# Two-block model on one core: how the rows of the last two expert blocks reach the output

**Profiler page.** How to read it: one execution, slowest core, us unless ns; L and a number is a source line. 1 busy time by engine, 2 the same in 40 slices (tenths; PEclk the granted TensorE clock), 3 DMA queues, 4 the chain that set the end, 5 groups by cost and what they waited for, 6 DMA issues and landing times. The chain is left out here.

```text
span 1961.1 us, 23708 instructions
## 1 busy us (share of the span) xinstructions
PE 1835.9 (94%) x8301; PEld 1332.2 (68%) x8301; DVE 1407.9 (72%) x2115; ACT 1031.0 (53%) x1597; POOL 100.4 (5%) x98
## 2 busy tenths in 40 slices
PE   7998999999999999999999988897899999999994
PEld 6887777777888777777755445554788666665662
DVE  5988555455698855546657976425999998999993
ACT  5644555444564455544532112203888877778871
POOL 1000000000000000000003201000000100000001
PEclk9999999999999999999999989998999999999997
DMA  7544444345554444434555422233999999999993
GB/s 236 172 140 145 135 129 119 119 120 178 168 172 141 147 132 121 126 119 143 173 161 159 130 87 96 86 111 118 363 380 375 388 415 408 416 417 416 415 405 110
DMA packets 134229, 411.33 MB, mean 210 GB/s; under 512 B 16316, under 2 KB 18108, under 8 KB 107232
## 3 DMA queue, kind: packets, MB, share of 16 engines
q1 hardware_dynamic: 128912, 405.47, 58.8%
q0 software_dynamic: 5200, 4.36, 0.8%
HBM read 406.55 MB, written 12.66 MB: 214 GB/s over the span
## 5 line engine op out<-in xcount | busy, mean ns | idle before, releaser
L1248 DVE TENSOR_TENSOR w_lo<-w_raw,w_hi 128x1024 fp32r<-128x1024 f32 x344 | 413.3, 1217 | 246.2 <-ACT w_hi L2235 226.0
L2235 ACT CAST w_hi<-w_raw 128x1024 fp32r<-128x1024 f32 x266 | 277.5, 1047 | 165.8 <-PE bank L713 156.9
L711 PE MATMUL bank<-w_hi,h_hi 128*128 128x512 f32 x800 | 326.7, 408 | 14.4 <-DVE w_lo L1248 13.7
L713 PE MATMUL bank<-w_hi,h_lo 128*128 128x512 f32 x800 | 315.2, 394 | 0.0
L712 PE MATMUL bank<-w_lo,h_hi 128*128 128x512 f32 x800 | 314.8, 393 | 0.0
L711 PEld LDWEIGHTS bank<-w_hi,h_hi 128*128 128x128 f32 x800 | 151.8, 190 | 51.0 <-issue 14.2
L713 PEld LDWEIGHTS bank<-w_hi,h_lo 128*128 128x128 f32 x800 | 152.0, 190 | 33.7
L2406 ACT ACTIVATE r<-bank,small 128x256 f32<-128x256 f32 (+1 forms) x152 | 63.9, 425 | 205.9 <-DVE small L1251 205.9
L712 PEld LDWEIGHTS bank<-w_lo,h_hi 128*128 128x128 f32 x800 | 152.4, 191 | 28.9
L762 PE MATMUL bank<-w_raw,h_all 128*128 128x512 f32 (+1 forms) x320 | 142.4, 601 | 1.1 <-DVE h_all L1248 1.1
L1248 DVE TENSOR_TENSOR w_lo<-r,w_hi 128x1024 fp32r<-128x1024 f32 x106 | 125.1, 1217 | 0.2 <-ACT w_hi L2532 0.2
(11 more groups left out here) (421 smaller groups left out, 3464.2 us busy)
## 6 DMA issues: line engine op xcount, KB each, us to landing
w_raw<-in_w_in SPq DMA_DIRECT2D x236, 512.0 KB, 3.7
r<-in_w_gate SPq DMA_DIRECT2D x70, 1024.0 KB, 7.3
w_raw<-in_w_down SPq DMA_DIRECT2D x70, 1024.0 KB, 7.3
r<-in_w_up SPq DMA_DIRECT2D x35, 1024.0 KB, 9.4
w_raw<-in_w_up SPq DMA_DIRECT2D x35, 1024.0 KB, 9.0
w_raw<-in_w_proj SPq DMA_DIRECT2D x48, 512.0 KB, 3.7
w_raw<-in_w_out SPq DMA_DIRECT2D x24, 512.0 KB, 4.1
w_raw<-in_w_mem_kv SPq DMA_DIRECT2D x8, 512.0 KB, 4.6
```

The lines of the kernel that those rows point to most:

```text
L711: e.matmul(out_, sh, mh, start=first, stop=False, skip_group_check=shared)
L713: return e.matmul(out_, sl, mh, start=False, stop=last, skip_group_check=shared)
L1248: o.did(v.tensor_tensor(out_, a, b, op), sem, value)
L2235: a.copy(halves(n)[0], raw_of(n)).then_inc(w_hi, 1)
```

**Starting point.**

- median of 3 runs: 1963.55 us
- the profiled execution: 1963.26 us, span 1961.1 us
- PE (TensorE) busy: 1835.9 us (94%)
- DVE (VectorE) busy: 1407.9 us (72%)
- ACT (ScalarE) busy: 1031.0 us (53%)
- POOL (GpSimd) busy: 100.4 us (5%)
- HBM read: 406.55 MB, 214 GB/s over the span

**Task.**

```python
def hier_moe(h, w_group, b_group, w_expert, b_expert, w_gate, w_up, w_down):
    ...
    combine = jnp.sum(jax.nn.one_hot(global_i, N_EXPERTS, dtype=F32) * top_w[..., None], axis=1)
    out = jnp.zeros(hf.shape, F32)
    for e in range(N_EXPERTS):
        hid = jax.nn.silu(t @ w_gate[e]) * (t @ w_up[e])
        out = out + combine[:, e:e + 1] * (hid @ w_down[e]).astype(F32)
    return out.reshape(bsz, seq, d).astype(h.dtype)

def hybrid_layer(x, ...):
    ...
    x = x + hier_moe(rms_norm_2(x, g_ffn), w_group, b_group, w_expert, b_expert, w_gate, w_up, w_down)
    return x
```

**Modification.**

- The indirect loads of the tokens' rows no longer follow the last store. They are issued behind the store of the third block from the end, go to other places in SBUF (`own_rows`), and rows of the last two blocks are not stored to y_rows at all. The last 64 rows of y_rows are set to zero early, behind the first block's store.
- The rows of the last two blocks are instead added by products: VectorE builds, for each of the two blocks and each half of the tokens, a 128 x 64 matrix of routing weights (token by slot, zero elsewhere) while block 2 runs; TensorE turns it at block 3; and four banks sum `last_weights` times `y_out` over both blocks. VectorE adds these banks to x.
- The high and low parts of the last block's two halved down units, which came up to 6 units ahead, are made at step 8 of the last block.
- ScalarE evicts both halves of the last block's rows; the output is written in four parts of 128 x 512.

```diff
@@ -550,7 +551,12 @@
         def halves_due(u):
-            return range(*(min(halved_before[u + i] + LOOK, len(halved_units)) for i in range(2)))
+            due = range(*(min(halved_before[u + i] + LOOK, len(halved_units)) for i in range(2)))
+            x, i = step_of(u)
+            if x < BLOCKS - 1:
+                return due
+            at_last = range(halved_before[first_unit(BLOCKS)], len(halved_units))
+            return [n for n in due if n not in at_last] + list(at_last if (x, i) == (BLOCKS - 1, 8) else ())
@@ -590,6 +596,13 @@
         gate_t, hid_whole = ([over_tile(f"{n}{i}", FF // 2, "r0", i * FF + j * FF // 2, F32)[:, :] for i in range(2)] for j, n in enumerate(("gate_t", "hid_whole")))
         gate_silu_t = [h[:, 0:FF // 2] for h in hid]
+
+        last_blocks = (BLOCKS - 2, BLOCKS - 1)
+        last_by_token = scratch[1][:, 0:2 * P].rearrange("p (w t s) -> p w t s", w=2, t=T)
+        of_last = scratch[1][:, 2 * P:3 * P].rearrange("p (t s) -> p t s", t=T)
+        last_mask = scratch[1][:, 3 * P:4 * P].rearrange("p (w s) -> p w s", w=2)
+        last_weights = scratch[0][0:P // 2, :].rearrange("p (w t s) -> p w t s", w=2, t=T)
+        own_rows = [[R[3][:, 0:D], R[3][:, D:2 * D]], [R[2][:, D:2 * D], R[0][:, D:2 * D]]]
@@ -1160,6 +1173,22 @@
                         if x and i == (2 if x < BLOCKS else 0):
                             turn_hidden(x - 1)
+                        if (x, i) == (3, 0):
+                            e.wait_ge(last_in, 1)
+                            b, bank = take(misc, ("last",))
+                            for w in range(2):
+                                for t in range(T):
+                                    c = (2 * w + t) * P
+                                    done_last = e.transpose(bank[0:P // 2, c:c + P], last_by_token[:, w, t, :], ident)
+                            done_last.then_inc(full[b], 1)
+                        if x == BLOCKS and i == 0:
+                            await_drained(("last",))
+                            ends = Banks([0, 1, 7, 5])
+                            for n in range(2):
+                                await_drained(("down", last_blocks[0], n))
+                                for t in range(T):
+                                    _, bank_end = take(ends, ("end", t, n))
+                                    e.matmul(bank_end[:, :], last_weights[:, 0, t, :], y_out[last_blocks[0] % 2][0:P // 2, n * CH:(n + 1) * CH], start=True, stop=False)
                         if x < BLOCKS and i in (0, 4):
@@ -1207,6 +1236,12 @@
                                 e.wait_ge(slots_ready, 2)
                             select(1, f)
+                for n in range(2):
+                    await_drained(("down", last_blocks[1], n))
+                    for t in range(T):
+                        b = acc[("end", t, n)][0]
+                        e.matmul(banks[b][:, :], last_weights[:, 1, t, :], y_out[last_blocks[1] % 2][0:P // 2, n * CH:(n + 1) * CH],
+                                 start=False, stop=True).then_inc(ends_summed, 1)
@@ -2043,6 +2078,21 @@
                 tt(row_i, before, beyond, ADD, rows_ready)
                 ts(position_i, position, -1.0, None, ADD, sem=own_rows_ready)
+
+            def last_rows():
+
+                places = counting[:, LAST_START[-1]:SLOTS]
+                for w, x in enumerate(last_blocks):
+                    ts(last_mask[:, w, :], places, offset_all[:, x:x + 1], None, ALU.is_gt)
+                o.prev()
+                tt(last_mask[:, 0, :], last_mask[:, 0, :], last_mask[:, 1, :], SUB)
+                for t in range(T):
+                    ts(of_last[:, t, :], places, position[:, t:t + 1], top1[:, t:t + 1], ALU.is_equal, MUL)
+                    ts(last_by_token[:, 1, t, :], places, position[:, T + t:T + t + 1], top2[:, t:t + 1], ALU.is_equal, MUL)
+                o.prev()
+                tt(of_last, of_last, last_by_token[:, 1, :, :], ADD)
+                o.prev()
+                tt(last_by_token, of_last.unsqueeze(1).to_broadcast([P, 2, T, P // 2]), last_mask.unsqueeze(2).to_broadcast([P, 2, T, P // 2]), MUL, last_in)
@@ -2149,16 +2199,24 @@
                         if (x, i) == (1, 5):
                             next(weighing)
-                b, n = acc[("down", BLOCKS - 1, 1)]
-                v.wait_ge(m_used, N_UNITS)
-                v.wait_ge(scattered[(BLOCKS - 1) % 2], 16 * ((BLOCKS - 1) // 2))
-                o.did(v.tensor_copy(y_out[(BLOCKS - 1) % 2][0:P // 2, CH:D], banks[b][0:P // 2, :]), drained[b], n)
+                        if (x, i) == (2, 5):
+                            o.prev()
+                            last_rows()
+                        if (x, i) == (3, 5):
+                            b, n, bank = await_full(("last",))
+                            o.did(v.tensor_copy(last_weights.rearrange("p w t s -> p (w t s)"), bank[0:P // 2, :]), drained[b], n)
                 for t in range(T):
                     v.wait_ge(in_y[t], 32)
-                    yt = R[2 + t][:, :].rearrange("p (c d) -> p c d", c=2)
-                    stt(x3[:, t, :], yt[:, 0, :], top1[:, t:t + 1], x3[:, t, :], MUL, ADD)
+                    stt(x3[:, t, :], own_rows[t][0], top1[:, t:t + 1], x3[:, t, :], MUL, ADD)
                     o.prev()
-                    stt(x3[:, t, :], yt[:, 1, :], top2[:, t:t + 1], x3[:, t, :], MUL, ADD, x_final)
+                    stt(x3[:, t, :], own_rows[t][1], top2[:, t:t + 1], x3[:, t, :], MUL, ADD)
+                o.prev()
+                for n in range(2):
+                    for t in range(T):
+                        v.wait_ge(ends_summed, n * T + t + 1)
+                        bank = banks[acc[("end", t, n)][0]]
+                        cols = slice(n * CH, (n + 1) * CH)
+                        tt(x3[:, t, cols], x3[:, t, cols], bank[:, :], ADD, x_final)
@@ -2611,10 +2669,11 @@
                             softmax(lg)
                             softmax(top2)
-                b, n = acc[("down", BLOCKS - 1, 0)]
                 a.wait_ge(m_used, N_UNITS)
                 a.wait_ge(scattered[(BLOCKS - 1) % 2], 16 * ((BLOCKS - 1) // 2))
-                a.copy(y_out[(BLOCKS - 1) % 2][0:P // 2, 0:CH], banks[b][0:P // 2, :]).then_inc(drained[b], 1)
+                for n in range(2):
+                    b, _ = acc[("down", BLOCKS - 1, n)]
+                    a.copy(y_out[(BLOCKS - 1) % 2][0:P // 2, n * CH:(n + 1) * CH], banks[b][0:P // 2, :]).then_inc(drained[b], 1)
@@ -2729,14 +2788,20 @@
             def moe():
                 norm_root()
-                for x in range(BLOCKS):
+                for x in range(last_blocks[0]):
                     store_rows(x)
+                    if x == 0:
+                        g.wait_ge(scattered[0], 16)
+                        o.did(g.memset(own_rows[0][0][0:P // 2, :], 0.0))
+                        o.prev()
+                        g.dma_start(d["y_rows"][LAST_START[-1]:SLOTS, :], own_rows[0][0][0:P // 2, :]).then_inc(rows_cleared, 16)
+                        g.wait_ge(rows_cleared, 16)
                 g.wait_ge(own_rows_ready, 1)
                 for i in range(2):
-                    g.wait_ge(scattered[i], 16 * ((BLOCKS + 1 - i) // 2))
+                    g.wait_ge(scattered[i], 16 * ((last_blocks[0] + 1 - i) // 2))
                 for t in range(T):
                     for c in range(2):
-                        g.indirect_dma_start(R[2 + t][:, c * D:(c + 1) * D], None, d["y_rows"][:, :],
+                        g.indirect_dma_start(own_rows[t][c], None, d["y_rows"][:, :],
                                              bass.IndirectOffsetOnAxis(ap=position_i[:, c * T + t:c * T + t + 1], axis=0),
@@ -2902,10 +2967,11 @@
                 for j in range(2):
                     load_down(x - 1, j, False)
-            for t in range(T):
-                s.wait_ge(x_final, t + 1)
-                s.dma_start(out[t * P:(t + 1) * P, :], x3[:, t, :]).then_inc(stored, 16)
-            s.wait_ge(stored, 16 * T)
+            for n in range(2):
+                for t in range(T):
+                    s.wait_ge(x_final, n * T + t + 1)
+                    s.dma_start(out[t * P:(t + 1) * P, n * CH:(n + 1) * CH], x3[:, t, n * CH:(n + 1) * CH]).then_inc(stored, 16)
+            s.wait_ge(stored, 32 * T)
```

More of the change, by code:

```diff
@@ L268, in build @@
         order_in, order_ready, in_blocks, hid_hi_made, hid_product, hid_halves, hid_done = (sem(n) for n in ("order_in", "order_ready", "in_blocks", "hid_hi_made", "hid_product", "hid_halves", "hid_done"))
+        last_in, rows_cleared, ends_summed = (sem(n) for n in ("last_in", "rows_cleared", "ends_summed"))
         starts_ready, rows_ready, own_rows_ready, window_hi, window_lo = (sem(n) for n in ("starts_ready", "rows_ready", "own_rows_ready", "window_hi_made", "window_lo_made"))
```

**Predicted.** Two waits at the kernel's end were taken to bound it: the tail gives 13 us, the blocked order 3.5, new work costs 0.6. Sum 16 us, so 1947.5 us, between 1943.5 and 1952.5.

**Effect.** Run time went down by 0.69%.

The kernel after the change took 1951.88 us (median of 4 runs, 1948.6 to 1952.94) against 1963.43 us before: ratio 0.9931, 95% interval 0.9916 to 0.9946. So it is faster by some 9 to 12 us; 1947.5 us was forecast.

What follows compares the result with a forecast made beforehand.

Steps and rivals of the forecast that it cites:

- the tail: Behind the last product: 19.9 us before, to become 7 us (four additions about 4 us, store 3.0 us), 13 fewer.
- The four products with weights behind the last block: After the last product: four weight products, of which two show, about 0.9 us.
- The second-last block's four products with weights: Products ahead of the last block's down products; the prediction's sum had no term for them.
- The last block's halves made later: Last two blocks: TensorE's 6.00 us wait for hid_part_lo goes, last block's product about 1929 against 1934.47; counted 3.5 us.
- the slower way: Masks stall weight loads, early y_rows loads delay last down loads 5 us or more, TensorE's clock falls: 1969 us; slower 0.03.
- Competition of the early loads with the last weight load: Near the end: early loads from y_rows compete with the last down load and take back perhaps 2 us.
- Masks on VectorE and four transposes: New work: masks at block 2, about 2 us in VectorE's gaps, and four transposes on busy TensorE: 0.6 us.
- the likeliest case: Whole kernel: 1947.5 us expected; faster by over 0.2% given 0.95.

**Why the prediction was right in the time and half wrong in its sum.**

The kernel took 1951.88 us in place of 1963.43. The main cause of the gain is the tail: the round trip of the last blocks' rows through DRAM no longer lies behind the last product. From the last block's eviction to the end the kernel took 19.93 us before and 7.56 us after. With the products with weights alone the tail was 7.50 us; with the later halves alone it stayed 20.01 us. So that part alone makes it.

- **The tail, forecast at 7 us after and 13 us saved.** The mechanism held, and 7.56 us and 12.4 us came out. That the size came so near is luck. The forecast named two evictions, 0.9 us of products and one addition, 2.7 us in all, and called them about 4 us; then 3.0 us for the store. Measured are 0.63 us from the eviction's start to the first product, 3.70 us of products, 0.69 us of the last addition and 2.5 us to the end. Products that took far more made up for an eviction that hid beside them, a shorter store and the part of the 4 us that no term explains.
- **The four products with weights behind the last block, priced so that two show at 0.9 us.** This step failed: all four show, and each costs twice as much. The price fits a row of eight matmul records read as eight products; it holds four, as an fp32 product leaves two records. Four products take 3.70 us at full clock, 0.93 us each. The Trainium skill, "FP8 and Floating Point Precision", section "TensorE Precision Notes", has true fp32 making four passes through the array. The trace agrees: 0.93 us against 0.23 us between the fp32r products of 512 columns beside them.
- **The second-last block's four products with weights, put at nothing.** This step failed too. They stand on TensorE ahead of the last block's down products, and the sum has no term for them. With the products with weights alone, the last block's halves made ahead as before, the stretch from the third-last block's store to the last eviction grew from 29.63 to 33.68 us: 1.7 us ahead of the second-last block's halved products, 2.3 us from the four products behind them.
- **The last block's halves made later, counted as 3.5 us.** The mechanism held and its gain was lost behind it. The wait of 6.00 us went, and the last block's hidden rows were ready 18.5 us behind the third-last block's store in place of 22.9, 4.4 us earlier. Later halves alone shortened the stretch ahead of the last eviction by 4.2 us, and beside the products with weights by 2.4 and 3.9 us in two profiles (33.68 to 31.26 and 29.75). But against the kernel before the changed kernel's stretch is 1.6 us longer in one profile and 0.1 us in the other. In place of the old wait came one of 2.46 us, ahead of the four products that need the second-last block's eviction; the clock fell from 1.00 to 0.50 as those products ran, and they and the whole down products behind them took 6.38 and 5.98 us in place of 3.70 and 3.65, 5.0 us more.
- **The clock, named only in the slower way, behind loads pushed back by 5 us or more.** A wait of 2.46 us, 2.64 us in a second profile, was enough. With nine spare products of 512 columns in that wait the clock stayed at 1.00 and the stretch took 26.1 us in place of 31.26; a repeat of that pair gave 26.0 against 29.75 us. The times show it less clearly: medians of 1952.0 against 1955.89 us in the repeat, with intervals that touch, and no difference in the first ratios to the kernel before (0.9929 and 0.9931), as executions differ by more upstream. The kernel before had the fall too, in its wait of 6.00 us; removing that wait gave back 1.9 us of halved products, which the forecast doesn't name either.
- **Competition of the early loads with the last weight load, perhaps 2 us.** Right: from issue to use that load took 6.5 us against 5.1 us before, and 5.0 us when the rows were loaded behind it. What was missed is that these 1.5 us lengthen the very wait in which the clock is lost; with the rows loaded late TensorE waited 0.91 us and its next products ran at full speed.
- **Masks on VectorE and four transposes, 0.6 us.** Seen, in about that size. Counted from the first block's store, the fourth block's store comes 0.8 to 1.4 us later than before in the six profiles of kernels that make the weights, and within 0.02 us of it in the kernel that doesn't. How much of it is left at the end can't be told: at the third-last block's store the six lie between 0.07 us earlier and 5.7 us later than before, as executions drift apart on the way.

The forecast's 16 us is what the change gives when the clock is kept up, by spare products in the wait or by later loads of the rows: 15.9 to 16.05 us less than before from the third-last block's store to the end. It comes out by terms that offset one another, as told above, so this is in part luck. The change as it was made gives 10.7 and 12.3 us in its two profiles; most of the difference is the clock. The time of 1951.88 us lies within the range given, but the likeliest case was 4.4 us too low, and when timed again 8.4 us.

The Trainium skill, "TensorE: Matmul & The Clock Gate", section "HAM oscillation — how this bites in real kernels", tells of a kernel whose TensorE waits for a DMA slice after slice and starts each next slice at the throttled clock, and advises ordering the work so that TensorE stays warm. The trace agrees in kind, with a wait of 2.46 us that hangs on a weight load and PEclk at 0.50 behind it, though here the first 0.8 us of the products still ran at 1.00. Two small edits kept the clock up: spare products in the wait, or loads of the rows held back so that they don't lengthen it.

**What to carry to other kernels.**

Rows that are produced last need not make the trip that all earlier rows make: adding the last blocks by products in place of a store, a load and an addition took 12.4 us of 19.9 off the end, while all other rows travelled in the shadow of the last blocks. When a wait on the path is removed, look for the next one behind it and for the clock in it: here hidden rows that were ready 4.4 us earlier gained nothing, as 5.0 us went to products at half clock. And compare distances from a common mark in the traces when executions differ by more upstream than the change moves.

**What the runs showed of the hardware.**

The clock fell while TensorE was already working again: in the change it was 1.00 through a wait of 2.46 us and fell to 0.50 about 0.8 us into the fp32 products behind it. It then stayed at 0.50 for about 10 us (1929.2 to 1939.4) of products without a gap in one execution and for about 7 us (1929.9 to 1936.8) in another of the same kernel, against about 3 us in the kernel with the later halves alone (PEclk 0.52, 0.63, 1.00 in stretches of 2 us). In the kernel before it fell inside the wait of 6.00 us, at about 1924.7, and was back at about 1931.5. Why it came back so late is not settled by these runs.

The last weight load, 1 MB, took 6.3 to 6.8 us from issue to use in the five profiles in which the four indirect loads from y_rows ran beside it, and 5.0 to 5.1 us in the three in which they did not.
